# The low halves of a split operand start 8 words later in their buffer, and everything behind the buffer moves by 32 bytes

**Trace summary.** The page is one execution under the profiler, slowest core; times in us unless marked ns, Lnnn a source line. Parts: engine busy times, 40 slices in busy tenths (PEclk is TensorE's granted clock), DMA queues, the critical chain, the costliest instruction groups (busy, mean ns, idle before and its releaser), DMA issues.

```text
span 3654.4 us, 56094 instructions
## 1 busy us (share of the span) xinstructions
PE 3561.1 (97%) x22572; PEld 3259.1 (89%) x22572; DVE 2283.6 (62%) x3965; ACT 1472.8 (40%) x2191; POOL 881.8 (24%) x795
## 2 busy tenths in 40 slices
PE   8999999999999999999999999999999999999998
PEld 8988999999897678888777877899999999999998
DVE  7445465554754546555677444479988886776775
ACT  7254453223725445222466444243333433333333
POOL 4010022111401012211113201035646662111110
PEclk9999999999999999999999999999999999999999
DMA  4211232222221123222221122248869999999894
GB/s 153 71 42 64 76 116 99 87 93 93 70 65 58 58 89 125 98 95 95 77 79 65 59 93 76 99 138 271 282 214 256 295 289 340 314 308 309 306 309 138
DMA packets 293617, 544.70 MB, mean 149 GB/s; under 512 B 138288, under 2 KB 187568, under 8 KB 292976
## 3 DMA queue, kind: packets, MB, share of 16 engines
q1 hardware_dynamic: 185248, 394.34, 32.3%
q0 software_dynamic: 27648, 100.68, 8.4%
q10 hardware_dynamic: 80464, 46.10, 4.3%
HBM read 483.67 MB, written 56.62 MB: 148 GB/s over the span
## 4 chain that ended last, share of the span: by engine, by line
PE 87%; DVE 7%; ACT 3%; issue 1%; POOL 1%; DMA 0%; SPq 0%; ACTq 0%; DVEq 0%; POOLq 0%
PE PSM L314 19%; PE PSM L315 19%; PE PSM L316 19%; PE PSM L208 5%; PE PSM L3157 5%; PE PSM L3158 5%; PE PSM L3159 5%; PE PSM L3133 3%; DVE PARTS L281 1%; ACT PARTS L272 1%; PE PSM L1058 1%; DVE MH L1738 1%; PE PSM L822 1%; PE PSM L1094 1%; DVE QK L1372 1%
## 5 line engine op out<-in xcount | busy, mean ns | idle before, releaser
L281 DVE TENSOR_TENSOR PARTS<-RAW,PARTS 128x1024 fp32r<-128x1024 f32 (+1 forms) x612 | 743.3, 1220 | 485.2 <-ACT PARTS L272 484.9
L272 ACT ACTIVATE PARTS<-RAW 128x1024 fp32r<-128x1024 f32 x612 | 645.4, 1057 | 936.7 <-PE PSM L316 486.6
L314 PE MATMUL PSM<-UX,PARTS 128*128 128x264 f32 (+3 forms) x2912 | 992.7, 341 | 24.9 <-DVE UX L2294 4.9
L315 PE MATMUL PSM<-UX,PARTS 128*128 128x264 f32 (+3 forms) x2912 | 976.3, 335 | 0.0
L316 PE MATMUL PSM<-UX,PARTS 128*128 128x264 f32 (+3 forms) x2912 | 975.4, 335 | 0.0
L314 PEld LDWEIGHTS PSM<-UX,PARTS 128*128 128x128 f32 x2912 | 550.7, 189 | 78.1 <-issue 9.0
L315 PEld LDWEIGHTS PSM<-UX,PARTS 128*128 128x128 f32 x2912 | 550.6, 189 | 32.4 <-issue 1.7
L316 PEld LDWEIGHTS PSM<-UX,PARTS 128*128 128x128 f32 x2912 | 549.6, 189 | 32.6
L3157 PE MATMUL PSM<-AC,PARTS 128*128 128x416 f32 x1024 | 359.9, 351 | 1.3 <-DVE AC L3454 1.3
L3158 PE MATMUL PSM<-AC,PARTS 128*128 128x416 f32 x1024 | 359.2, 351 | 0.0
L3159 PE MATMUL PSM<-AC,PARTS 128*128 128x416 f32 x1024 | 359.2, 351 | 0.0
(11 more groups left out here) (516 smaller groups left out, 5830.1 us busy)
## 6 DMA issues: line engine op xcount, KB each, us to landing
RAW<-w_ff_dram SPq DMA_DIRECT2D x128, 512.0 KB, 3.2
RAW<-peer_u_dram SPq DMA_DIRECT2D x128, 512.0 KB, 4.9
RAW<-peer_v_dram SPq DMA_DIRECT2D x128, 512.0 KB, 5.1
RAW<-w_in_dram SPq DMA_DIRECT2D x116, 512.0 KB, 3.3
acts_dram<-MQ ACTq DMA_DIRECT2D x128, 208.0 KB, 4.2
MQ<-acts_dram SPq DMA_DIRECT2D x128, 208.0 KB, 3.9
MQ<-gates_dram SPq DMA_DIRECT2D x128, 208.0 KB, 4.8
RAW<-w_mix_o_dram SPq DMA_DIRECT2D x32, 512.0 KB, 3.3
```

Source lines behind the costliest of these rows:

```text
L272: e.activation(p[:, 0:1024], self.raw.of(i), ACT.Copy).then_inc(S.sem, S.tick("w", i))
L281: e.tensor_tensor(p[:, 1024:1024 + n], r[:, 0:n], p[:, 0:n].bitcast(F), SUB).then_inc(V.sem, V.tick("w", i))
L314: e.matmul(dst, wh[k], xh_[k][:, lo:hi], start=(k == 0), stop=False, skip_group_check=True)
L315: e.matmul(dst, wh[k], xl_[k][:, lo:hi], start=False, stop=False, skip_group_check=True)
```

**Old kernel.**

| buffer | before | remainder by 256 | after | remainder by 256 | low part against high part, remainder by 256 |
|---|---|---|---|---|---|
| PARTS | 48736 | 96 | 48736 | 96 | |
| UX | 81504 | 96 | 81504 | 96 | before 0, after 32 |
| AC | 115296 | 96 | 115328 | 128 | 0 |
| HD | 130816 | 0 | 130848 | 32 | 64 |
| GOH, GOL | 164608, 181504 | 0, 0 | 164640, 181536 | 32, 32 | 0 |
| XU | 158304 | 96 | 158336 | 128 | 0 |
| HO | 191584 | 96 | 191616 | 128 | 0 |

**Computes.**

```
# first block, two layers, 528 tokens
u = rms_norm(h, norm_mix_pre[l]);  proj = u @ w_in[l]
y_r = retention_branch(...) @ w_ret_o[l];  y_a = attention_branch(...) @ w_att_o[l]
mix = (sigmoid(gate_r) * y_r + sigmoid(gate_a) * y_a) @ w_mix_o[l]
h = h + rms_norm(mix, ...);  u = rms_norm(h, norm_ff_pre[l])
h = h + rms_norm(square(relu(u @ w_ff1[l])) @ w_ff2[l], norm_ff_post[l])
# second block, 512 tokens
x = x + hybrid_mixer(rmsnorm(x), w_in, ...)          # gated delta rule and a linear recurrence
x = x + memory_cross_attention(rmsnorm(x), rmsnorm(mem), ...)
x = x + peer_ffn(rmsnorm(x), wq, subkeys, u_tab, v_tab)   # 16384 single-neuron experts, 16 of them per head
return rmsnorm(x, norm_final_w)
```

**Change tried.** The low tiles `ul[k]` begin 8 words (32 bytes) later within UX, which grows by 8 words. All buffers allocated behind UX move by 32 bytes: CN, QK, WK, SG, GOH, GOL, TM, OA, HD, FY, FT, XL, AB, M, ME, AC, MQ, CH, HO and XU. The small scratch in UF moves by 16 words within its tiles, since the low tiles now reach 8 words further. No instruction is added, removed or moved on any engine, and none changes its size: only start addresses differ.

```diff
-        UX = ctx.enter_context(nc.sbuf_tensor("UX", [128, 16 * TT], FR))
+        UX = ctx.enter_context(nc.sbuf_tensor("UX", [128, 16 * TT + 8], FR))
...
-        ul = [UX[:, (8 + k) * TT:(8 + k) * TT + TT] for k in range(8)]
+        ul = [UX[:, 8 + (8 + k) * TT:8 + (8 + k) * TT + TT] for k in range(8)]
...
-        xtm4, four3 = spare[:, :, 416:480], spare[:, 0:3, 480:512]
-        few = [[few_[:, 64 * i:64 * i + 64] for i in range(3)], [spare[:, i, 480:512] for i in range(3)]]
-        few_index = [few_i, spare[:, 3, 480:512].bitcast(U32)]
+        xtm4, four3 = spare[:, :, 432:496], spare[:, 0:3, 496:528]
+        few = [[few_[:, 64 * i:64 * i + 64] for i in range(3)], [spare[:, i, 496:528] for i in range(3)]]
+        few_index = [few_i, spare[:, 3, 496:528].bitcast(U32)]
```

**Predicted.** TensorE was taken as the bound, busy 3561.1 of 3654.4 us. Four terms, -1.1 + 4.6 + 1.4 + 0 = +4.9 us on that span, plus 1.1 us for the median, gave 3660 us; range 3628 to 3675.

**After the run.** New time over old: 1.0044, so close to no change.

The changed kernel took 3672.7 us (median of 5 runs, 3654.1 to 3674.2) against 3655.54 before: ratio 1.0044, interval 1.0031 to 1.0057. That is slower by 0.44%, inside the range given (3628 to 3675), but not the "within 0.2%" that the forecast of 3660 stood for. The five runs are not one cloud: the profiled one took 3654.1, the four others 3672.5 to 3674.2. Twelve more runs in a later batch fell the same way, seven from 3651.3 to 3655.6 and five from 3669.1 to 3672.6, none between; their ratio is 1.0021 (1.0006 to 1.0035). The mean granted clock is 0.991 to 0.993 in the long runs and 0.990 to 0.992 in the short ones, so the clock does not make them long. The kernel before has no such gap: 3647.7 to 3656.8 in 35 runs beside the later batch.

The account below looks back on a forecast made before the run.

Parts of the forecast that it names:

- Term 4: AC moves by 32 bytes, high and low parts alike: 0 us, with 3.7 us to either side.
- Term 3: XU and HO lose starts with PARTS' own remainder: +1.4 us, with ends 0 and +2.8.
- Term 1: Buffers behind UX, mainly HD, move by 32 bytes against PARTS: -1.1 us, with 0 as the other end.
- Term 2: The low part of UX leaves its high part by 32 bytes: +4.6 us, with ends 0 and 9.3.
- the faster rival: In UX's streams equal starts of high and low parts collide, so moving the low part saves: 3641 us, chance 0.32.
- the slower rival: UX's unequal low part costs in full, 9.3 us, plus XU's 2.8 and AC's 3.7: 3670 us, chance 0.27.

Follow-up runs that it names:

- pad_only: The kernel before with UX 8 words larger and its low parts left in place, so only the buffers behind UX move by 32 bytes; ratio 1.0001.
- scan_apart: The kernel before with AC's high part at remainder 96 and its low part 32, 64 and 128 bytes off in the three slots; run once, 188.3 ns.

**Why the prediction was half right.**

**The frame held.** The change acts through the distance of matmuls on TensorE alone; no wait and no transfer changed the sum. The address does matter: 416 columns took 186.67, 188.33, 190.5 and 193.33 ns, with one instruction form at one clock. The Trainium skill, "TensorE: Matmul & The Clock Gate", section "Back-to-back issue gap", gives N / 2.4 + 2.5 ns for an isolated matmul (an estimate from it is 175.8 ns for 416 columns), and says that in a stream of weight loads and matmuls both set the spacing. The prediction left the second half out; this kernel is such a stream, and the distances above are all longer than the formula's and depend on placement.

**Where the time fell is in part luck.** None of the 17 runs lies near the forecast of 3660: they end at 3655.6 and begin again at 3669.1. The first batch drew four long runs of five, so its median is a long one; the median of the later batch is 3655.5. The range holds both because it was drawn wide for the rivals, and not because the prediction saw two patterns.

**Term 4 failed: "placement seems to be worth nothing here. I take 0, with 1.2 ns on 3072 matmuls, 3.7 us, to either side."** Measured: -1.67 ns (-5.1 us) or +5.0 ns (+15.4 us). The two placements that the trace offered, UX and AC at 416 columns, were both a multiple of 64 bytes from the remainder of the weights, as the table of addresses showed; 32 off that grid was outside what they could speak for. I had drawn the bound from the spread of other streams, and there was a third possibility that a sum of averages has no place for: a stream with two stable distances. Which group the median of the changed kernel falls in is decided here alone.

**Term 3, taken as +1.4 with +2.8 as its far end, measured +3.8.** XU and HO went to 233.3 ns, past UX's 231.6. The mechanism was right (they lose what sets them apart), the end was drawn at the nearest row instead of past it.

**Term 1, taken as -1.1, measured -3.4 at 512 columns and, for the padding alone, -1.2 more at 264.** Right in sign; the reference by GOH/GOL was too mild. In the changed kernel itself HD at 264 columns rose to 122.1, where the prediction looked for 121.5.

**Term 2, taken as +4.6, measured 2.6** by the distances of the two kernels that differ by it alone (their ratios allow more), with another split: most of it in UX and HD at 264 columns, nothing at 416, a small gain at 512. The sign was right and the faster rival's idea wrong, but the sign was inferred from the wrong row. The prediction took HD's excess over GOH/GOL, 1.6 ns at 512 columns, for the price of a low part 64 bytes off. In pad_only HD keeps that offset and only its start moves, and it takes 230.0 ns, less than GOH/GOL's 232.3; and in scan_apart such an offset costs next to nothing. So most of that excess belonged to HD's start. An unequal low part does cost in UX, but the row it was priced from does not show it, and that the sign came out is in part luck.

**The rivals.** The outcome of the long runs lies at the slower rival's time, 3670, but not by its mechanism. Its place was UX's stream at L315 and its cause the unequal low part; AC came along with 3.7 us. The runs have 15.4 us in AC, whose low and high parts are alike, in about half of the runs, and 2.6 for the low parts of UX, where it had 9.3. That its time fits is luck.

**What to carry to other kernels.**

Where TensorE is the bound, read distances between starts per buffer before believing that identical matmuls cost the same: here placement moved them by up to 7 ns, 3 to 6%. When a change shifts a buffer under a long uniform stream, take several runs and look at each one, since a profile is one draw. Other starts for such a stream, and a pad behind a buffer, are cheap to try: they cost a few words of memory and no instruction. Whether leading tiles with chosen addresses are needed for the short pattern is not shown.

**What the runs showed of the hardware.**

- Several distances are whole numbers of the time of 16 columns at 2.4 GHz (6.667 ns): 28 and 29 for 416 columns (186.67, 193.33), 34 and 35 for 512 (226.7, 233.3), 17 and 18 for 256 (113.4, 119.9). The columns alone are 26, 32 and 16. The 188.33 ns of AC before are 28.25, an average over four: in the trace they repeat as three of 189 to 191 ns and one of 183 or 184. Other means, such as 190.5, 229.9 and 231.6, are no whole numbers.
- Both patterns of AC at 128 are stable for about 3000 matmuls, and a stream's distance does not follow from its own addresses alone: HD at equal addresses took 121.1 or 122.1 ns, AC at 96 took 188.33 or, entered from the long pattern, 186.67.
- What collides is open. Reads of the moving data against those of the next weights would fit, since AC's start by remainder of 64 against PARTS goes with the kind of pattern, and since the product where ME is the stationary operand went from 119.9 to 113.4 ns when ME's start moved. That move was 64 bytes, which leaves the remainder by 64 as it was, so this remainder is not the whole rule. But no run moved PARTS, or took the weight loads away, so that is argued and not shown.
